# Fourteen early expert slots move from VectorE dot products to paired TensorE products, and the lent ids are spread by bf16 picking rows

## The edit

The plan now has 30 paired slots: `PAIR_AT` is 0, 1, 4, 5, 8, 9, ... 56, 57. The first seven pairs (slots 0 to 25) are plain slots of groups 0 and 2 that go through the lender's path, with the diagonal `fold` times the own gate in place of `lent_g`; the last eight pairs are the lender's. The order of routing is 0, 1, 2 before any slot (before: 1, 0, and 2 at slot 2), and the later pieces of VectorE's work stand at other slots. The lent ids are spread to all partitions by one transpose of the two small parts of the id, a copy to bf16, and 16 matmuls with bf16 rows that pick and scale, in place of 16 scaled diagonals on ScalarE and 8 float32 matmuls. The dots of plain slots write over `u` in place of a scratch tile, and the one-hot tiles have one buffer in place of two.

```diff
-LEND_AT = [30 + 4 * (n // 2) + n % 2 for n in range(TOPK)]
-PAIRS = TOPK // 2
+EARLY_PAIRS = 7
+PAIRS = EARLY_PAIRS + TOPK // 2
+PAIR_AT = [4 * (n // 2) + n % 2 for n in range(2 * PAIRS)]
+LEND_AT = PAIR_AT[2 * EARLY_PAIRS:]
...
-ROUTE_2, BORROW_2, FRONT_ROWS, LEND, ROUTE_3, ASK, HOT_ROWS = 2, 4, 5, 8, 10, 13, 15
+FINAL_ROWS, BORROW_2, ROUTE_3, FRONT_ROWS, LEND, ASK, HOT_ROWS, LATE_ROWS = 2, 3, 6, 7, 10, 11, 14, PAIR_AT[-1] + 3
...
-HOT_AT = [16, 17, 19, 21]
-HOT_SUMS = [18, 19, 21, 23]
+HOT_AT = [14, 15, 18, 22]
+HOT_SUMS = [15, 18, 22, 26]
...
-            act.wait_ge(lender_ids, 1)
-            act.wait_ge(pool_made, 1)
-            for r in range(TOPK):
-                x = LENT + ASKS[LENDER] + r
-                f(lent_diag[:, r, :], ident[:, :], ACT.Copy, scale=lent[:, x:x + 1]).then_inc(lent_diag_ready, 1)
             copy_q(2)
+            copy_scores(2)
+            act.wait_ge(ids_turned, 1)
+            f(ids_t[:, :], ps[0:2 * TOPK, 2, 0:P], ACT.Copy).then_inc(ids_t_ready, 1)
...
-                if c >= 2:
-                    dve.wait_ge(lent_g_done, c - 1)
-                v.tensor_tensor(hot_p[c % 2][:, :, :],
+                if c:
+                    dve.wait_ge(lent_g_done, c)
+                v.tensor_tensor(hot_p[:, :, :],
...
             def expert_dot(s):
...
-                v.scalar_tensor_tensor(out=unused[:, :], in0=spot(s)[:, 0:D], scalar=1.0, in1=hf_tok[:, :], op0=ALU.mult,
-                                       op1=ALU.mult, accum_out=dot[:, s:s + 1]).then_inc(dot_ready, 1)
+                u = spot(s)[:, 0:D]
+                v.scalar_tensor_tensor(out=u, in0=u, scalar=1.0, in1=hf_tok[:, :], op0=ALU.mult, op1=ALU.mult,
+                                       accum_out=dot[:, s:s + 1]).then_inc(dot_ready, 1)
...
             def pair_weights(b):
...
+                gel_t = ps[:, 3, P:2 * P].rearrange("p (a t) -> p a t", a=2)
+                if b < EARLY_PAIRS:
+                    for n in range(2):
+                        hg, k = PLAN[PAIR_AT[2 * b + n]]
+                        dve.wait_ge(gate_ready, GATE_MADE.index(hg) + 1)
+                        v.scalar_tensor_tensor(out=pair_diag[:, n, :], in0=gel_t[:, n, :], scalar=gate[:, hg, k:k + 1],
+                                               in1=fold[:, 0:OWN], op0=ALU.mult, op1=ALU.mult).then_inc(pair_ready, 1)
+                    return
...
             first_eight()
+            route(0)
             route(LENDER)
-            route(0)
+            route(2)
             borrow(0, TOPK - ALONE)
...
             def spread_lent():
 
+                pe.wait_ge(lender_ids, 1)
+                nc.tensor.transpose(ps[0:2 * TOPK, 2, 0:P], sels[1].rearrange("p a r -> p (a r)"), ident[:, :]).then_inc(ids_turned, 1)
                 pe.wait_ge(hf_tok_ready, 1)
-                pe.wait_ge(q_t_ready, 2)
-                for n in range(2):
-                    pe.wait_ge(lent_diag_ready, (n + 1) * TOPK // 2)
-                    for b in range(2):
-                        ins = mm(bank(4 * n + b), ones[:, :], lent_diag[:, (2 * n + b) * 4:(2 * n + b + 1) * 4, :].rearrange("p r e -> p (r e)"),
-                                 start=True, stop=True)
-                    ins.then_inc(lent_spread, 1)
+                pe.wait_ge(ranges_made, 2)
+                pe.wait_ge(ids_t_ready, 1)
+                for r in range(TOPK):
+                    ins = mm(bank(4 * (r // 8) + r % 8 // 4)[:, r % 4 * P:(r % 4 + 1) * P], pick_row[:, r, :], ids_t[:, :],
+                             start=True, stop=True)
+                    if r % 8 == 7:
+                        ins.then_inc(lent_spread, 1)
...
             for hg in range(HG):
                 if hg >= 2:
                     pe.wait_ge(q_tok_ready, hg - 1)
+                if hg == 3:
+                    spread_lent()
                 for p in range(2):
                     project_wide("wq", 2 * hg + p, 2 + hg % 2, 0, lambda k: hfd[:, k, 0, :])
-                if hg == 2:
-                    spread_lent()
+                if hg == 3:
                     pe.wait_ge(lent_ready, 2)
...
             def turn_u(n):
 
                 if n == 0:
-                    pe.wait_ge(lent_g_ready, 2 * HOT_CHUNKS)
-                wait_rows(pe, LEND_AT[n])
-                u = spot(LEND_AT[n])
+                    pe.wait_ge(q_t_ready, HG)
+                    pe.wait_ge(sc_copied, HG)
+                if n == 3:
+                    pe.wait_ge(final_rows_ready, 2)
+                wait_rows(pe, PAIR_AT[n])
+                u = spot(PAIR_AT[n])
```

More of the change, by code:

```diff
@@ L123 @@
 for _s in range(SLOTS):
-    if _s not in LEND_AT:
+    if _s not in PAIR_AT:
         SUM_ORDER.append(_s)
[L126 to L129, removed]
+    if _s in PAIR_AT[3::2] or _s == PAIR_AT[-1] + 2:
+        _b = PAIR_AT.index(_s) // 2 - 1 if _s in PAIR_AT else PAIRS - 1
+        SUM_ORDER += PAIR_AT[2 * _b:2 * _b + 2]
+DOT_SLOTS = [_s for _s in range(SLOTS) if _s not in PAIR_AT]
 SUM_AT = [SUM_ORDER.index(_s) for _s in range(SLOTS)]
 PIECES = 5
-ROUTE_2, BORROW_2, FRONT_ROWS, LEND, ROUTE_3, ASK, HOT_ROWS = 2, 4, 5, 8, 10, 13, 15
+FINAL_ROWS, BORROW_2, ROUTE_3, FRONT_ROWS, LEND, ASK, HOT_ROWS, LATE_ROWS = 2, 3, 6, 7, 10, 11, 14, PAIR_AT[-1] + 3
 PARTS = 3
@@ L335, in build @@
         pick = sb("pick", [P, 2, TOPK, TOPK])
-        sel = sb("sel", [P, 2, TOPK])
+        sels = [sb(f"sel{b}", [P, 2, TOPK]) for b in range(2)]
         x_mid_tok = y_tok
@@ L351, in build @@
         extra = [sb(f"extra{b}", [P, CHUNK]) for b in range(EXTRA)]
-        unused = sb("unused", [P, D])
         hot_r = sb("hot_r", [P, PARTS, TOPK, OWN], BF16)
-        hot_at = sb.at
-        hot_p = [sb(f"hot_p{b}", [P, P, HOT_N], BF16) for b in range(2)]
+        hot_p = sb("hot_p", [P, P, HOT_N], BF16)
         along = sb("along", [P, P, HOT_N], BF16)
@@ L366, in build @@
         weight = sb("weight", [P, SLOTS])
+        u_t_at = sb.at
+        u_t = sb("u_t", [P, KC, 2, P])
         assert sb.at <= RING_AT
[L368 to L371, removed]
+        sb = Region(u_t_at)
+        pick_row = sb("pick_row", [2 * TOPK, TOPK, P], BF16)
+        ids_t = sb("ids_t", [2 * TOPK, P], BF16)
         lent_g = Region(silu_row_at)("lent_g", [P, TOPK, OWN])
@@ L393, in tiles @@
             return ps[:, n, 0:KC * w].rearrange("p (k t) -> p k t", t=w)
-        def hot_bank(c):
-            return 4 if c % 2 else 6
         def col(name, n=0):
@@ L483, in build @@
         gel_turned, pair_ready, ranges_made = sem("gel_turned"), sem("pair_ready"), sem("ranges_made")
-        lent_diag_ready, lent_spread, lent_ready = map(sem, ("lent_diag_ready", "lent_spread", "lent_ready"))
+        ids_turned, ids_t_ready = sem("ids_turned"), sem("ids_t_ready")
+        lent_spread, lent_ready = sem("lent_spread"), sem("lent_ready")
         lender_ids = sem("lender_ids")
-        asks_ready, asks_turned, asks_t_ready = map(sem, ("asks_ready", "asks_turned", "asks_t_ready"))
+        asks_turned, asks_t_ready = sem("asks_turned"), sem("asks_t_ready")
         hot_ready, lent_g_done, lent_g_ready = map(sem, ("hot_ready", "lent_g_done", "lent_g_ready"))
@@ L585, in _ @@
             pool.wait_ge(mrg_tok_ready, 1)
+            step.link(g.memset(pick_row[:, :, :], 0.0))
+            for n, worth in enumerate((float(NK), 1.0)):
+                step.link(g.affine_select(pick_row[:, :, :], pick_row[:, :, :], pattern=[[-1, TOPK], [0, P]],
+                                          compare_op=ALU.not_equal, fill=worth, base=-n * TOPK, channel_multiplier=1))
             g.iota(along[:, :, :], pattern=[[1, P], [0, HOT_N]], base=0, channel_multiplier=0,
@@ L740, in gate_e @@
             def gate_e(hg):
-                act.wait_ge(logits_ready, ROUTED.index(hg) + 1)
+                act.wait_ge(logits_ready, hg + 1)
                 f(gate[:, hg, :], gate[:, hg, :], ACT.Exp, accum_out=gsum[:, hg:hg + 1]).then_inc(gate_exp, 1)
@@ L757, in _ @@
                 f(lent[:, n * D:(n + 1) * D], banks2(4 * n, D), ACT.Copy).then_inc(lent_ready, 1)
-            copy_scores(2)
+            gate_e(0)
             gate_e(LENDER)
-            gate_e(0)
             copy_q(3)
             copy_scores(3)
+            gate_e(2)
             def copy_u(n):
@@ L778, in expert_weight @@
                 hg, k = PLAN[s]
-                dots = s - sum(at < s for at in LEND_AT)
+                dots = DOT_SLOTS.index(s)
                 act.wait_ge(dot_ready, dots + 1)
@@ L784, in expert_weight @@
                 if dots >= 4:
-                    act.wait_ge(v_used, SUM_AT[OWN_SLOTS[dots - 4]] + 1)
+                    act.wait_ge(v_used, SUM_AT[DOT_SLOTS[dots - 4]] + 1)
                 f(diag[dots % 4][:, :], fold[:, 0:OWN], ACT.Copy, scale=weight[:, s:s + 1]).then_inc(diag_ready, 1)
@@ L789, in _ @@
             for s in range(SLOTS):
-                if s == ROUTE_2:
+                if s == FINAL_ROWS:
                     act.wait_ge(final_rows_done, 1)
@@ L798, in _ @@
                     act.wait_ge(asks_turned, 1)
```

(93 more changed lines are left out.)

6 lines of the change are left out of this document (1 added, 5 removed).

## What the kernel has to compute

```python
best, pos = lax.top_k(cand.reshape(n_tok, PEER_HEADS, PEER_TOPK * PEER_TOPK), PEER_TOPK)
experts = jnp.take_along_axis(cand_idx.reshape(...), pos, axis=-1)
g = jax.nn.softmax(best, axis=-1)
u = peer_u[experts]
v = peer_v[experts]
a = jax.nn.gelu(jnp.einsum('thkd,td->thk', u, xc), approximate=False) * g
return jnp.einsum('thk,thkd->td', a, v)
```

## The kernel as it stood

| what | value |
|---|---|
| median of 3 runs | 380.18 us (379.25 to 382.5) |
| the profiled execution, its own time | 380.56 us |
| its span on the slowest core (core 1) | 378.6 us (all cores 372.2 to 378.6) |
| TensorE busy / VectorE / ScalarE / GpSimd | 294.0 / 212.8 / 120.1 / 96.8 us |
| moved by DMA | 120.08 MB, mean 317 GB/s |
| DMA share 185 to 205 us | 1.00, 0.98 (per 10 us) |
| DMA share 255 to 275 us | 0.86, 0.93 |
| DMA share 285 to 355 us | 0.98 to 1.00 |
| VectorE busy in 215 to 285 us | 8.55 to 9.65 of each 10 us |

### Its profile

How to read it: one execution, slowest core, us unless ns; L and a number is a source line. 1 busy time by engine, 2 the same in 40 slices (tenths; PEclk the granted TensorE clock), 3 DMA queues, 4 the chain that set the end, 5 groups by cost and what they waited for, 6 DMA issues and landing times.

```text
span 378.6 us, 5441 instructions; the slowest of 8 cores (372.2 to 378.6 us)
## 1 busy us (share of the span) xinstructions
PE 294.0 (78%) x2042; PEld 176.5 (47%) x2042; DVE 212.8 (56%) x473; ACT 120.1 (32%) x301; POOL 96.8 (26%) x97
## 2 busy tenths in 40 slices
PE   2979799369889695785588674457987999979777
PEld 1566477236456555653246420114414566545425
DVE  1233758942681359436759899998993222221244
ACT  3142243111250102021634263423254444443332
POOL 1000002960002112017022345123464344451000
PEclk9999899779999989688568856556687788998989
DMA  7999999999999999999999949998999999999981
GB/s 204 320 332 339 349 343 337 344 349 325 325 338 341 336 333 352 338 344 341 325 324 316 336 149 300 345 363 287 299 322 339 333 345 341 344 337 336 315 304 36
DMA packets 18161, 120.08 MB, mean 317 GB/s; under 512 B 2901, under 2 KB 3285, under 8 KB 4009
## 3 DMA queue, kind: packets, MB, share of 16 engines
q0 software_dynamic: 9744, 62.26, 48.7%
q1 hardware_dynamic: 8208, 57.28, 45.1%
q10 hardware_dynamic: 184, 0.20, 0.2%
HBM read 126.42 MB, written 0.26 MB: 335 GB/s over the span
## 4 chain that ended last, share of the span: by engine, by line
PE 43%; DVE 24%; DMA 21%; ACT 4%; issue 4%; SPq 2%; POOL 0%; DVEq 0%; POOLq 0%
DMA ring<-in_ada_mix 9%; PE ps L1610 9%; DMA ring<-in_experts,idx 7%; DVE unused L1202 7%; PE ps L1402 5%; DMA ring<-in_ada_rows 5%; PE ps L1665 3%; PE ps L1673 3%; DVE found L1125 2%; PE ps L1390 2%; PE ps L1566 2%; PE ps L1334 2%; DVE ring L855 2%; SPq L532 1%; PE ps L1486 1%
## 5 line engine op out<-in xcount | busy, mean ns | idle before, releaser
L603 POOL DMA_INDIRECT ring<-in_experts,idx x44 | 46.3, 1053 | 76.9 <-PE ps L1610 46.2
L1610 PE MATMUL ps<-ring,diag 128*64 128x512 f32 x156 | 51.8, 785 | 17.3 <-ACT diag L786 15.2
L1202 DVE SCALAR_TENSOR_TENSOR unused<-ring,hf_tok 128x1024 f32<-128x1024 f32 x39 | 47.7, 1224 | 18.2 <-DMA ring<-in_experts,idx 16.1
L855 DVE SCALAR_TENSOR_TENSOR ring<-ring,silu_row 128x1024 f32<-128x1024 f32 x24 | 29.8, 1286 | 4.7 <-DMA ring<-in_ada_rows 4.7
L1610 PEld LDWEIGHTS ps<-ring,diag 128*64 128x64 f32 x156 | 11.5, 166 | 44.4 <-ACT diag L786 29.7
L1210 DVE TENSOR_TENSOR pair_diag<-ps,lent_g 128x128 f32<-128x128 f32 x8 | 2.3, 292 | 42.6 <-PE ps L1680 42.6
L781 ACT ACTIVATE gel<-dot 128x1 f32<-128x1 f32 x48 | 9.6, 200 | 52.3 <-DVE unused L1202 50.3
L769 ACT ACTIVATE u_t<-ps 128x1024 f32<-128x1024 f32 x16 | 16.3, 1025 | 22.9 <-PE ps L1665 20.8
L1673 PEld LDWEIGHTS ps<-u_t,hfd 128*64 128x64 f32 x256 | 16.3, 150 | 7.3 <-ACT u_t L769 4.0
L1673 PE MATMUL ps<-u_t,hfd 128*64 128x128 f32 x256 | 17.5, 296 | 2.5 <-ACT u_t L769 2.5
L603 POOL DMA_INDIRECT extra<-in_experts,idx x12 | 13.3, 1105 | 22.8 <-PE ps L1610 20.8
(11 more groups left out here) (303 smaller groups left out, 516.3 us busy)
## 6 DMA issues: line engine op xcount, KB each, us to landing
ring<-in_ada_rows SPq DMA_DIRECT2D x12, 1024.0 KB, 29.6
ring<-in_ada_mix SPq DMA_DIRECT2D x8, 1024.0 KB, 23.3
ring<-in_w_gate SPq DMA_DIRECT2D x8, 1024.0 KB, 31.0
ring<-in_wq SPq DMA_DIRECT2D x8, 1024.0 KB, 22.7
ring<-in_w_poolx SPq DMA_DIRECT2D x4, 1024.0 KB, 17.2
ring<-in_w_out SPq DMA_DIRECT2D x4, 1024.0 KB, 16.0
x_t<-in_x_t SPq DMA_DIRECT2D x3, 1024.0 KB, 20.6
ring<-in_uqk SPq DMA_DIRECT2D x2, 1024.0 KB, 32.9
```

Source lines behind the costliest of these rows:

```text
L603: g.indirect_dma_start(out=spot(s)[:, :], out_offset=None, in_=a["experts"], in_offset=at, bounds_check=EXPERTS - 1, oob_is_err=False).the ...
L855: ins = v.scalar_tensor_tensor(out=rows[:, n, :], in0=rows[:, n, :], scalar=1.0, in1=silu_row[:, :], op0=ALU.mult, op1=ALU.mult, accum_out ...
L1202: v.scalar_tensor_tensor(out=unused[:, :], in0=spot(s)[:, 0:D], scalar=1.0, in1=hf_tok[:, :], op0=ALU.mult, op1=ALU.mult, accum_out=dot[:, ...
L1610: ins = mm(ps[half * OWN:(half + 1) * OWN, 2, :], weights, rows[:, half * D // 2:(half + 1) * D // 2], start=(s == SUM_ORDER[0]), stop=(s ...
```

## Expected

Transfers were taken to bound the kernel from about 185 us on. Of 7.7 us without transfers 5 us would come back, all else bound by the same bytes: 380.2 - 5 = 375 us, range 371 to 381.

## Timing with the edit

New time over old: 1.0437, so slower.

The changed kernel is slower: 397.15 us median (396.24 to 399.77) against 379.72 us for the kernel before in the same comparison, a ratio of 1.0437 (95% interval 1.0365 to 1.051). That is 17.4 us more. The profiled execution took 396.24 us, its span on core 1 is 394.5 us, and all cores lie between 389.3 and 394.5 us. In some executions of any of these kernels one die shows a lower granted clock and takes longer: the ratios leave such executions out, the medians in us do not, so the two differ a little. The forecast was 375 us, with a range of 371 to 381 us.

The account below looks back on a forecast made before the run.

Parts of the forecast that it names:

- holes in the transfers: 215 to 235 us, 5.7 us without transfers, and 255 to 275 us, some 2 us; 5 of 7.7 us expected back.
- What bounds the kernel: From about 185 us on, transfers bind; DMA share at or near 1.00 except where gathers come late.
- The relief of VectorE: The change takes 14 dots of 1.23 us, 17 us, from VectorE, 86 to 97% busy while TensorE waited for diagonals.
- TensorE's idle time as room for the new work: Idle time to 285 us, about 25 us, and later slack take up to 47 us of added transposes and products.
- The late first release: First buffer freed only after two transposes, a pair's products and the final rows, so part of the early hole stays.
- early hole: 215 to 235 us: DMA shares 0.59 and 0.84, 5.7 us without transfers; GpSimd waits 9.5 us for a buffer.
- The bf16 spreading and the earlier routing: Nearly removes 6.83 us of spreading; TensorE reaches last projections about 7 us earlier; group 2's search ends before its gathers.
- The other side: TensorE becomes the bound: 47 us more work against some 40 us slack, about 385 us; slower by over 1% 0.10.

## Review

### Why the prediction was wrong

The forecast was a gain of 5 us, from closing holes in the transfers; the kernel lost 17.4 us.

**What bounds the kernel: right.** The transfers do, and any time in which no gather is under way is lost. Over 195 to 285 us the slowest core had 8.3 us without transfers before and 27.3 us after. The difference of 19.0 us covers the 15.9 us between the two spans; where the other 3 us came back was not taken apart. Over all kernels that were profiled the time went up and down broadly with this sum: 4.4 to 5.1 us at ratios of 0.994 to 0.998, 11.9 and 13.2 us at 1.011 and 1.025, 18.5 to 27.3 us at 1.036 to 1.044.

**The relief of VectorE: real, smaller than forecast, and worth nothing.** VectorE was called the engine that kept TensorE waiting, and fourteen dots less would take 17 us from it. Its busy time did fall, but by 10.4 us: the fourteen new pair weights cost 3.3 us, and an unchanged group of 24 instructions before 150 us took 3.9 us longer. More than the size, the step took less work to mean less waiting. The change put the pair weights into VectorE's program at slots 4, 8, 12, ..., each behind a long chain: two transposes, two copies on ScalarE, sixteen products, a gelu, and one more transpose that TensorE makes only after it has transposed a row set of the next pair. VectorE stood idle for 33.3 us in front of these weights in 205 to 285 us; before, no wait there was above 1.0 us. Behind the first of them stood the routing of group 3 and the next dots, and the search that lends and the search of group 3 stood behind later ones. The first and longest wait of core 1:

```profile
223.69 0.48 DVE L1212 SCALAR_TENSOR_TENSOR pair_diag<-ps,gate,fold 128x64 f32<-128x64 f32 x2 [19.00 <-PE ps L1692]
```

An engine takes its instructions strictly in order here: nothing of the routing, whose scores had been ready since 194.6 us, ran in those 19 us. (Some 3.5 us of them come from a late start on ScalarE, told in the last section; on the six cores without it this wait was 12.8 to 13.9 us.) The Trainium skill says the same in "PSUM — Partial Sum Buffer", section "Engine vs sequencer instructions": the queues of ScalarE, VectorE and GpSimd are strict FIFO. The trace agrees.

**TensorE's idle time as room for the new work: the step that failed.** The prediction set 47 us of added work against about 25 us of idle time, as two sums. The idle time was waiting for VectorE: of 23.5 us in 205 to 285 us before, 18.7 us were waits for diagonals of ScalarE, which for their part waited for VectorE's dots. With the pairs each engine waits for the other in turn. In 205 to 285 us TensorE was busy for 60.4 us, only some 4 us more than the 56.5 us of before, and it used this to release fewer buffers: 32 gathers were issued by 285 us, where the kernel before had issued 41. Only the sums were compared, not which instruction stands behind which. The size was too high as well: over the whole span TensorE's busy time rose by 19.6 us, or by about 25 us without the 5 us that the cheaper spreading saved. The pairs were priced at a low clock; sixteen transposes that were forecast at 3.69 us took 2.33 us at 199.57 us, where the granted clock was 0.81.

**The main cause and its two parts.** It is the early pairs. With them taken back and all else of the change kept, the ratio was 0.998 (0.995 to 1.001). Their larger part is the order of waits. With three pieces moved and no work taken out (final residual rows two slots later, routing of group 3 and the lending search ahead of the first pair's weights), the ratio fell from 1.037 (1.029 to 1.045) to 1.011 (1.005 to 1.016) on the same chip. On cores 4 to 7, where neither kernel had a late start on ScalarE and the clock was nearly the same (0.861 and 0.865), the median core went from 390.1 to 378.8 us, by 11.3 us. The smaller part is TensorE's added work. With most of it also taken out of the reordered kernel, the time fell by a further 5.9 us, to a ratio of 0.994 (0.991 to 0.998). Taken out of the changed kernel as it was, it left a ratio of 1.025 (1.021 to 1.029). So the order is the larger part whichever of the two goes first: 2.6 or 3.1 points of ratio, against 1.6 or 1.2 to 1.9.

**The late first release: seen, but too small in the sum.** The prediction said that the first buffer is freed only after two transposes, a pair's products and the final rows, and let "part of the early hole" stay for it. That buffer was filled again at 220.70 us on core 1, 9.8 us later than before (5.6 to 9.2 us later on cores 4 to 7), and the share of 215 to 225 us fell to 0.31 there instead of rising from 0.59. (On cores 4 and 6 it was 0.90, and their holes lay later, down to 0.47 in 245 to 255 us.) Links were left out of that chain. One is the late start on ScalarE, about 3.5 us on core 1, which the kernel before did not have. The others are that ScalarE, in order too, copies the final rows and loads a table (1.28 us) before it makes the first weight. On "ScalarE: Activation LUTs", section "What ACT_TABLE_LOAD costs", the Trainium skill has about 1,283 ns for the load itself; the trace agrees with its 1.28 us. Moving the final rows alone brought the first release back to 209.54 us and still left the ratio at 1.040 (1.038 to 1.043), and moving the routing alone left 1.036 (1.024 to 1.049). Neither shows a gain in the slowest core's time, though the mean time without transfers over the eight cores fell to 15.2 and 12.6 us from 21.7. That each of the two serial places held back the gain of the other fits this, but it is not shown: both runs had a higher granted clock in that stretch (0.85 to 0.91 against 0.71 to 0.73), and the lending search was moved only together with the two.

**The bf16 spreading and the earlier routing: as forecast, and worth nothing that can be told from noise.** Sixteen bf16 matmuls took 1.86 us (184.32 to 186.18 us) in place of 6.83 us, and the search for group 2 ended at 201.4 us, well ahead of its gathers. With the early pairs taken back this closed the hole at 215 us (share 0.99), but 3.3 us without transfers turned up at 195 to 205 us, and the time was the same within its interval.

**The other side.** The way to a slower kernel was given as TensorE becoming the bound, at about 385 us and a chance of one in ten. It was the right engine for the smaller part of the loss. The larger part, waiting in turn, was not in the prediction at all.

### What to carry to other kernels

When work moves from one engine to another, draw the chain of one item across the engines and ask for each engine's program what stands behind each new wait: idle time that is itself a wait for the other engine is no room for new work. Put independent work (here 8 us of routing) ahead of the first wait for a long chain. And when two serial places follow one another, undo both at once before dropping either as a cause: here each alone left a ratio of 1.036 or 1.040, no gain that could be told, and both together with one more search moved left 1.011.

### What was not expected of the hardware

On some cores ScalarE started a copy out of PSUM some microseconds after its input was there. On core 1 the two transposes of the first pair had ended by 201.9 us and the copy began at 205.38 us, marked as released by "remote"; on core 3 the second of the two copies waited 3.34 us, on cores 4 to 7 nothing of the kind. Core 3, then core 4:

```profile
205.34 1.02 ACT L768 ACTIVATE u_t<-ps 128x1024 f32<-128x1024 f32 x1 [3.34 <-remote]
...
200.11 2.01 ACT L768 ACTIVATE u_t<-ps 128x1024 f32<-128x1024 f32 x2 [6.17 <-PE ps L1677]
```

It came again on cores 1 and 3 when the changed kernel was run once more, and on one core each with the routing moved alone and with all three pieces moved; the kernel before shows none. In the microseconds of core 1's wait one packet of an instruction queue moved 0.02 MB on that core. The Trainium skill describes in "Runtime: NRT & Kernel Launch", section "Instruction fetch mechanics", that each engine's instructions come in blocks of 16 KiB over a DMA queue of its own, and calls this mostly hidden. A late block on busy DMA engines would fit the wait, but cores without the wait show such a packet too, and no run took it apart: the cause stays open. Cores 1 and 3 were the slowest of the changed kernel (394.5 and 393.7 us), so it may be in the reported time with some 2 us; the cores without it were slow as well (389.3 to 392.2 us, in the kernel before at most 378.6), so it is not the loss.

The granted clock did not follow TensorE's load alone. In the changed kernel, on core 1, its mean was 0.60 in 215 to 225 us and 0.58 in 245 to 255 us, with waits for VectorE in between (7.14 and 3.24 us busy of each 10). It was 0.81 from 275 to 315 us and 1.00, the higher of its two levels (2.4 GHz), in 325 to 335 us, and in both TensorE was busy for the whole time.
